# Another order in one transformer-block kernel: the attention heads, the opening loads and the PSUM banks

### Which function is being tuned?

```python
h = rms_norm(x, g_mix)                                   # x: 1024 x 1024
q_a, f_a, i_a, o_a, q_b, k_b, v_b = split(h @ w_in)      # seven blocks of 512 columns
y_a = hgrn2_mixer(q_a, f_a, i_a, o_a, lower_bound)       # gated linear recurrence, 4 heads
y_b = stick_breaking_mixer(q_b, k_b, v_b)                # causal attention, 8 heads of 64
gate_a, gate_b = split(sigmoid(h @ w_gate))
x = x + (gate_a * (y_a @ w_proj_a) + gate_b * (y_b @ w_proj_b)) @ w_out
x = x + cross_attention(rms_norm(x), rms_norm(mem), w_xq, w_xkv, w_xo)   # 256 memory rows
x = x + swiglu(rms_norm(x), w_ffn_in, w_ffn_out)         # inner width 2816
out = rms_norm(x, g_final)
```

### What does the change do?

The kernel computes the same. What is changed:

- **Opening:** the first input tile is loaded before the weights, and the first piece of unit 0 is 2 KB per partition instead of 4 (`FIRST`). So that this piece holds both quarters of the tiles 0 and 1, unit 0 lies tile by tile in memory (`first`, `at_`). PE goes tile by tile through both quarters from the start. DVE makes the first `X_lo` ahead of the first `W_lo`.
- **Norm sum:** the matmul by ones stands behind two tiles of quarter 2 instead of four.
- **Gates:** `gate_out(2)` moves ahead of the decays of the heads 0 and 1.
- **Banks:** the value tiles i use the banks 2, 3, 4, 5 and the own units 3 and 2. The value tiles wait for `f_left` 2, and only their third tile for 3; the tiles of v wait for the gates only from the third on.
- **Attention:** unit 24's splits move behind `turned(3)` and the work of head 4, on both engines. For the last heads the memory keys 5, 6 and 7 stand between the steps of the heads 6 and 7 on PE; their pairs lie in the two halves of a bank, and DVE takes them out in pairs. ACT's splits of unit 27 and 28 move ahead, each by one step of the heads.
- The places of the split weights from unit 30 on follow another cycle.

```diff
-W_SLOT = (... [1, 0, None, 1, 0, 1, 1, 4, 0, 1, 4, 0, 1] + [(2, 3, 4, 0, 1)[(u - 31) % 5] for u in range(31, UNITS)])
+W_SLOT = (... [1, 0, None, 1, 0, 1, 1, 4, 0, 1, 4, 0] + [(2, 3, 1, 4, 0)[(u - 30) % 5] for u in range(30, UNITS)])
...
+FIRST = D // 2
...
-            return ps[:, 2, (j % 2) * M:(j % 2 + 1) * M] if j < 2 else ps[:, (2, 5)[j % 2], 0:M]
+            return ps[:, 5 if j in (4, 5) else 2, (j % 2) * M:(j % 2 + 1) * M]
...
-            sp.dma_start(raw[0][:, 0:D], weights[0, :, 0:D]).then_inc(sem["first_in"], 16)
             for i, (k0, k1) in enumerate(X_PARTS):
                 sp.dma_start(x_raw[:, k0:k1], xT[:, k0:k1]).then_inc(x_in[i], 16)
+                if i == 0:
+                    sp.dma_start(raw[0][:, 0:FIRST], weights[0, :, 0:FIRST]).then_inc(sem["first_in"], 16)
                 if i == 1:
-                    sp.dma_start(raw[0][:, D:], weights[0, :, D:]).then_inc(raw_in[0], 16)
+                    sp.dma_start(raw[0][:, FIRST:], weights[0, :, FIRST:]).then_inc(raw_in[0], 16)
...
-            first_forget(0, 0, 2)
-            begin(U_F)
-            first_forget(1, 0, 2)
-            for k in range(2, KT):
+            for k in range(KT):
+                if k == 2:
+                    begin(U_F)
                 for h in range(2):
                     mm = first_forget(h, k, k + 1)
...
             begin(U_F + 1)
-            forget(2, 0, 4)
+            forget(2, 0, 2)
             pe.wait_ge(sem["x_sq"], KT - 1)
...
-            tick(forget(2, 4, KT), "f2")
+            tick(forget(2, 2, KT), "f2")
...
-            pe.wait_ge(sem["f_left"], 3)
+            pe.wait_ge(sem["f_left"], 2)
             token_tiles("i", U_I, ...
...
             scores(6)
             memory_keys(4)
             scores(7)
+            memory_keys(5)
             turn_a(6)
+            memory_keys(6)
             values(6)
             turn_a(7)
-            memory_keys(5)
+            memory_keys(7)
             values(7)
-            memory_keys(6)
-            memory_keys(7)
...
-            pe.wait_ge(sem["km_left"], 7)
             linear(U_WA, yaT_hi, yaT_lo, 0, 4)
...
             gate_and_key(1)
+            gate_out(2)
             decay(0)
             decay(1)
             decayed_key(0)
             decayed_key(1)
-            gate_out(2)
             gate_out(3)
...
             stick_gates(3)
             keys_hi(2)
             turned(2)
-            split_hi(24)
             turned(3)
             stick_gates(4)
+            split_hi(24)
             stick_gates(5)
...
             stick_gates(6)
+            split_hi(27)
             stick_gates(7)
             turned(6)
-            split_hi(27)
+            split_hi(28)
```

More of the change, by code:

```diff
@@ L324, in columns @@
                         pe.wait_ge(sem[ready], k + 1)
-                    wh, wl = (w[s][:, (c * KT + k) * P:(c * KT + k + 1) * P] for w in (W_hi, W_lo))
+                    at_ = 2 * k + c if u == U_F else c * KT + k
+                    wh, wl = (w[s][:, at_ * P:(at_ + 1) * P] for w in (W_hi, W_lo))
                     for n, (w, a) in enumerate(((wh, hi), (wh, lo), (wl, hi))):
@@ L418, in token_tiles @@
                                 pe.wait_ge(sem[f"{name}_left"], i + 1)
-                            elif name == "v" and t == 1:
-                                pe.wait_ge(sem["gate_left"], 4)
-                            mm = rows(u + part, window(X_hi, t), window(X_lo, t), 4 * part, ps[:, TILE_BANK[i], :],
+                            elif name == "v" and part == 0 and t >= 2:
+                                pe.wait_ge(sem["gate_left"], t + 1)
+                            elif name == "i" and part == 0 and t == 2:
+                                pe.wait_ge(sem["f_left"], 3)
+                            mm = rows(u + part, window(X_hi, t), window(X_lo, t), 4 * part, ps[:, (I_BANK if name == "i" else V_BANK)[i], :],
                                       part == 0, part == 1)
@@ L445, in own_unit @@
                         pe.wait_ge(sem["gate_left"], b - 4)
-                tick(rows(u, window(X_hi, 0), window(X_lo, 0), 4 * (u % 2), ps[:, 5 - b % 2, :], u % 2 == 0, u % 2 == 1), f"u{u}")
+                tick(rows(u, window(X_hi, 0), window(X_lo, 0), 4 * (u % 2), ps[:, 3 - b % 2, :], u % 2 == 0, u % 2 == 1), f"u{u}")
             own_unit(4)
@@ L842, in _, with input_lo @@
             dve.memset(ones[:], 1.0).then_inc(sem["ones_made"], 1)
+            def input_lo(k):
+                dve.wait_ge(sem["x_hi"], k + 1)
+                dve.scalar_tensor_tensor(X_lo[:, k], x_raw[:, k], vec[:, V_MIX + k:V_MIX + k + 1], X_hi[:, k].bitcast(F32),
+                                         ALU.mult, ALU.subtract).then_inc(sem["x_lo"], 1)
+            dve.wait_ge(sem["vec_in"], 16)
+            input_lo(0)
             dve.wait_ge(sem["hi_first"], 1)
-            dve.tensor_tensor(W_lo[0][:, 0:D], raw[0][:, 0:D], W_hi[0][:, 0:D].bitcast(F32), ALU.subtract).then_inc(sem["lo_first"], 1)
-            dve.wait_ge(sem["vec_in"], 16)
+            dve.tensor_tensor(W_lo[0][:, 0:FIRST], raw[0][:, 0:FIRST], W_hi[0][:, 0:FIRST].bitcast(F32), ALU.subtract)\
+               .then_inc(sem["lo_first"], 1)
             l0, l1 = vec[:, V_LB0:V_LB0 + 4], vec[:, V_LB1:V_LB1 + 4]
@@ L857, in add_square @@
                 dve.tensor_tensor(SQ[:], sq[0][:] if n == 1 else SQ[:], sq[n % 4][:], ALU.add).then_inc(sem["x_sq"], 1)
[L859 to L862, removed]
+            for k in range(1, KT):
+                input_lo(k)
                 if k == 1:
                     hi_made(dve, 0)
-                    dve.tensor_tensor(W_lo[0][:, D:], raw[0][:, D:], W_hi[0][:, D:].bitcast(F32), ALU.subtract).then_inc(sem["lo_dve"], 1)
+                    dve.tensor_tensor(W_lo[0][:, FIRST:], raw[0][:, FIRST:], W_hi[0][:, FIRST:].bitcast(F32), ALU.subtract)\
+                       .then_inc(sem["lo_dve"], 1)
                 if k >= 4:
@@ L1522, in _ @@
             turned(7)
-            split_hi(28)
             split_hi(29)
@@ L1680, in _stream @@
     columns = lambda w: [_columns_unit(w, c) for c in range(0, w.shape[1], 256)]
-    units = columns(f_a) + by_column(i_a) + by_column(q_b) + by_column(q_a) + by_column(o_a) + by_column(w_gate) + by_column(v_b)
+    first = f_a[:, 0:256].reshape(KT, P, 256).transpose(1, 0, 2).reshape(P, 2048)
+    units = [first] + columns(f_a[:, 256:]) + by_column(i_a) + by_column(q_b) + by_column(q_a) + by_column(o_a) + by_column(w_gate) + by_column(v_b)
     units += [mem.T.reshape(KT, P, M).transpose(1, 0, 2).reshape(P, KT * M)]
```

50 lines of the change are left out of this document (26 added, 24 removed).

### What did one profiled run look like?

How to read it: one execution, slowest core, us unless ns; L and a number is a source line. 1 busy time by engine, 2 the same in 40 slices (tenths; PEclk the granted TensorE clock), 3 DMA queues, 4 the chain that set the end, 5 groups by cost and what they waited for, 6 DMA issues and landing times.

```text
span 533.4 us, 6029 instructions; the slowest of 8 cores (521.8 to 533.4 us)
## 1 busy us (share of the span) xinstructions
PE 497.0 (93%) x2368; PEld 416.9 (78%) x2368; DVE 342.9 (64%) x344; ACT 283.3 (53%) x318; POOL 0.2 (0%) x4
## 2 busy tenths in 40 slices
PE   0999899999999999999969969999999989999995
PEld 0787688888888888877968969877788768888884
DVE  1793974235876536567944593699763688778783
ACT  3845454344674213755431541686665796666753
POOL 0000000000000000000000000000000000000000
PEclk9999989999889999999997977888998978888999
DMA  7960420625953004020201397589974799999201
GB/s 203 336 221 0 159 79 1 237 80 165 308 194 122 0 1 154 6 79 0 80 15 65 106 316 288 176 257 315 329 249 174 230 323 347 339 348 346 117 1 40
DMA packets 13564, 90.72 MB, mean 170 GB/s; under 512 B 1632, under 2 KB 1888, under 8 KB 3040
## 3 DMA queue, kind: packets, MB, share of 16 engines
q1 hardware_dynamic: 12816, 88.63, 49.6%
q10 hardware_dynamic: 720, 1.70, 1.1%
HBM read 89.81 MB, written 0.52 MB: 169 GB/s over the span
## 4 chain that ended last, share of the span: by engine, by line
PE 76%; DVE 11%; ACT 6%; issue 5%; DMA 2%; SPq 0%; ACTq 0%; DVEq 0%
PE ps L341 45%; PE ps L328 13%; PE ps L786 6%; DVE W_lo L836 3%; PE ps L563 3%; DMA x_raw<-x_t 2%; ACT W_hi L1289 1%; DVE el L1075 1%; PE ps L455 1%; PE ps L484 1%; DVE Kb L839 1%; PE ps L552 1%; PE ps L354 1%; ACT Kb L1289 1%; PE ps L662 1%
## 5 line engine op out<-in xcount | busy, mean ns | idle before, releaser
L836 DVE TENSOR_TENSOR W_lo<-raw,W_hi 128x2048 fp32r<-128x2048 f32 x78 | 176.9, 2287 | 62.1 <-ACT W_hi L1289 60.9
L1289 ACT ACTIVATE W_hi<-raw 128x2048 fp32r<-128x2048 f32 (+1 forms) x77 | 144.7, 1892 | 81.0 <-PE ps L341 52.7
L341 PE MATMUL ps<-W_hi,X_hi 128*128 128x512 f32 x184 | 75.6, 411 | 2.4 <-DVE fx L881 2.4
L341 PE MATMUL ps<-W_hi,X_lo 128*128 128x512 f32 x184 | 74.1, 403 | 0.0
L341 PE MATMUL ps<-W_lo,X_hi 128*128 128x512 f32 x184 | 74.0, 402 | 0.0
L328 PE MATMUL ps<-X_hi,W_hi 128*128 128x512 f32 x128 | 42.7, 415 | 14.0 <-DVE X_lo L861 14.0
L341 PEld LDWEIGHTS ps<-W_hi,X_hi 128*128 128x128 f32 x184 | 36.0, 196 | 9.7 <-DVE fx L881 2.8
L341 PEld LDWEIGHTS ps<-W_hi,X_lo 128*128 128x128 f32 x184 | 36.1, 196 | 7.8
L341 PEld LDWEIGHTS ps<-W_lo,X_hi 128*128 128x128 f32 x184 | 36.0, 196 | 7.0
L328 PE MATMUL ps<-X_lo,W_hi 128*128 128x512 f32 x128 | 41.3, 405 | 0.0
L328 PE MATMUL ps<-X_hi,W_lo 128*128 128x512 f32 x128 | 40.8, 401 | 0.0
(11 more groups left out here) (228 smaller groups left out, 818.2 us busy)
## 6 DMA issues: line engine op xcount, KB each, us to landing
raw<-weights SPq DMA_DIRECT2D x79, 1024.0 KB, 9.8
x_raw<-x_t SPq DMA_DIRECT2D x3, 1024.0 KB, 13.8
raw<-weights SPq DMA_DIRECT2D x2, 512.0 KB, 9.0
x_raw<-x_t SPq DMA_DIRECT2D x2, 512.0 KB, 10.0
mask<-constants ACTq DMA_DIRECT2D x1, 512.0 KB, 4.1
X<-x_own ACTq DMA_DIRECT2D x1, 512.0 KB, 10.6
gfin<-g_final_rows ACTq DMA_DIRECT2D x1, 512.0 KB, 14.3
out_own<-X SPq DMA_DIRECT2D x2, 256.0 KB, 2.3
```

The source lines that it names most:

```text
L341: mm = pe.matmul(bank, a(kx + k), w, start=(first and k == 0 and n == 0), stop=(last and k == 3 and n == 2), skip_group_check=True)
L836: dve.tensor_tensor(W_lo[s][:], raw[RAW_SLOT[u]][:], W_hi[s][:].bitcast(F32), ALU.subtract).then_inc(sem["lo_dve"], 1)
L1289: return act.activation(dst, src, func, **kw)
```

### How long did it take before?

| | us |
|---|---|
| median of 3 runs | 534.22 (533.63 to 534.48) |
| the profiled execution, its own time | 535.14 |
| its span on the slowest core (core 4) | 533.4 |
| spans of the other cores | 521.8 to 531.0 |
| PE busy on core 4 | 497.0 (93%) |
| DVE, ACT busy on core 4 | 342.9, 283.3 |

### Faster or slower?

The edit saved 4.1% of the run time.

The kernel after takes **512.05 us** (median of 4 runs, 511.71 to 513.45); the kernel before takes 534.03 us beside it. The ratio is 0.9593 (95% interval 0.9573 to 0.9613): 22.0 us less, where the sum was 21.2. The profiled execution took 511.71 us, its span is 509.9 us on core 6.

What follows compares the result with a forecast made beforehand. PE, busy 497.0 of 533.4 us on the slowest core, was taken as the bound. 6.6 + 7.6 + 7.0 = 21.2 us off the profiled 535.14 gives 513.9, the median 0.9 lower: 513 us, range 510.5 to 517.5.

Steps and rivals of the forecast that it cites:

- the sum: Whole kernel: gains of 6.6, 7.6 and 7.0 us add to 21.2 us less, giving 513 us; chance 0.60.
- The first term: Opening and gates: earlier PE start and norm sum, no wait for `fx`, first value tile at full rate; 6.6 us.
- the step to the norm sum: Opening: tile 2's `X_lo` ends at 19.41 us as before, then 84 matmuls bring PE there at 38.7 us.
- The second term: Head 3: without unit 24's split ahead of `turned(3)`, the 12.1 us stretch takes 4.5 us; gain 7.6 us.
- The third term: Heads 6 and 7: memory keys 4 to unit 27 take 18 to 22 us instead of 27.0; gain 7 us.
- the middle of 5 and 9: Heads 6 and 7: gain 9.0 us at clock 1.00, 5.0 at 0.82; 7 us was taken.
- The input came sooner: Opening, rival claiming the opposite: queue start limits the first tile, PE starts at 13.96 us as now; 515.5 us, chance 0.12.
- the wait of the last heads: Heads 6 and 7, rival: `values(6)` waits again, gain lost, 520 us; chance 0.13 shared with a bound weight stream.
- the stream of weights: Behind the attention, rival: weight loading is the bound, last heads' gain given back, 520 us; chance 0.13 shared with the moved wait.
- The clock: Attention and gates, rival: PE without pauses held at 0.82; 97 us of work eat 21.2 us, 130 give 542; chance 0.04.

Runs made afterwards that it cites:

- its second set: The kernel after, unchanged, run again beside the experiments on a chip with a higher granted clock: 497.1 us, ratio 0.9559 to the kernel before.

### Why was the prediction right, point by point?

- **The first term, 6.6 us: right in its sum, but on the core shown in part by luck: two errors inside offset each other.** PE starts at 10.67 us (11.1 forecast), waits neither for `fx` nor, on this core, for the sum of squares, and the value tiles begin at 61.84 us (61.6). Alone it gave 7.1 us. What missed is the step to the norm sum. The working let tile 2's `X_lo` end at 19.41 us as before, since the bytes ahead of it are the same; it ends at 17.76. Over the eight cores it ends at 16.9 to 20.4 us before (median 18.5, four cores at 19.2 or later) and at 17.3 to 18.4 after (median 17.75). What the working left out is when the load is issued: before, SP took 2.50 us on core 4 to issue the rest of unit 0, and the load of the tiles 2 and 3 left at 5.11 us (4.26 to 5.14 on seven cores; the eighth, at 3.05 us, has the earliest tile 2), while after it leaves at 3.04 to 3.05 us on every core. That this is the whole cause was not tested. With the tile the sum of squares ends at 37.20 us instead of 38.85. Core 6 nevertheless has its norm sum only at 39.19 us, since its 84 matmuls ran at a clock of 0.87; the median of the cores is 37.8, 1.1 us ahead of the forecast. On three of the other cores the norm sum starts some 0.05 us behind the sum of squares, so the forecast that these two meet within 0.1 us holds there, and DVE's sum, not PE, is what bounds this step.
- **The second term, 7.6 us: right.** No wait, 1.73 + 2.82 = 4.55 us against 4.5 worked out, and head 5's gates come in time. Alone it gave 8.4 us (7.5 to 9.3).
- **The third term, 7.0 us: the mechanism right, the size low, and the reason given for its clock wrong.** The stretch takes 19.2 us (18 to 22 forecast), a gain of 7.8 us; at full clock 17.87 us, a gain of 8.7 (18.0 and 9.0 forecast). DVE's `aT` of head 6 is out at 304.07 us and PE comes to it at 306.17: 2.1 us of slack, not 0.9. The middle of 5 and 9 was taken "because the change lifts work into that stretch of heavy DMA". But the clock does not follow the DMA share: it is 1.00 at a share of 1.02 in the kernel after itself, and 1.00 at 0.99 in the same stretch of its second set. So the middle came close, but not for the reason given.
- **The sum.** Taken singly the three parts gave 7.1 + 8.4 + 8.3 = 23.8 us, together 22.9 (21.9 to 23.9). The difference lies within the intervals: the parts add up as far as can be measured.
- **The rivals.** The input came sooner; the wait of the last heads went and did not move; the stream of weights gave nothing back, at a DMA share of 0.98 to 1.02. The clock is about what it was: 0.943 to 0.952 on the cores after, 0.946 to 0.955 on the cores 0 to 3 before.

What the gain consists of is clearer than it was: in the chains of the runs at the higher clock, some 9 of the 23 us (1.9 behind `fx`, 3.2 and 4.1 behind the two `aT`) are no waiting but work at half rate behind a wait.

### What carries over to other kernels?

Price a wait of the bounding engine with the stretch behind it: here a wait of 4.2 us cost about 7.6, and filling it with useless matmuls won back 5.8 us at two places without removing anything. Where two engines share a hand-over, move the blocking work behind it on both, or the slower list still decides. A landing time that a term rests on should be read on all cores, and together with the time at which its load is issued.

### What did the runs show of the hardware that was not expected?

The half rate behind a wait did not come each time. In the kernel before PE fell to half rate behind the wait of 2.4 us for `fx` and behind those of 3.6 to 4.2 us for `aT`, in the kernel after behind the 2.4 us for `hid`, there only about 1 us after it had started again. In the kernel with the input alone in front the same 2.4 us for `fx` was followed by half rate on three cores (first value tile 4.60 to 4.62 us, granted clock 0.63 on core 0) and by full rate on the other five (3.02 to 3.06 us, 1.00 on core 2). So what a wait of this length costs behind itself differs between the cores of one run. Behind waits of 1.35 and 1.40 us (`qxT`, and `aT` with DVE's split alone moved) the rows show full rate.

The clock of dense work on all eight cores differed between sets of runs with the same program. In the stretch from 420 to 460 us of the kernel after, first as profiled above, then in the run of the experiments:

```profile
420.00:460.00 40.00, 40.00 (x159) 33.21 (x158) 31.70 (x22) 26.15 (x22) 0.00 (x0) 0.83 1.00 344
```

```profile
420.00:460.00 40.00, 40.00 (x181) 32.98 (x180) 35.02 (x25) 30.36 (x24) 0.00 (x0) 1.00 1.00 340
```

PE is busy throughout and the DMA share is 1.00 in both. The Trainium skill, page "TensorE: Matmul & The Clock Gate", Part 1, says that a current limiter takes a die to 13/16 of its clock while three or more of its cores multiply densely. The first row agrees (0.83), the second does not (1.00). What decided between them was not found.
